# A transformer block on one core: TensorE's products walk their columns in chunks alternating between the row's two halves

### What does this kernel compute?

```python
g = jax.nn.sigmoid(gates.reshape(B, S, N_BRANCH, D_MODEL))          # "gate": h @ w_in, last columns
merged = (g[:, :, 0] * (y_a @ w_branch_a[l])                         # "branch"
          + g[:, :, 1] * (y_b @ w_branch_b[l])
          + g[:, :, 2] * (y_c @ w_branch_c[l]))
x = x + rms_norm(merged @ w_out[l], post_mix_norm[l])                # "out"
h2 = rms_norm(x, pre_ffn_norm[l])
gate, up = jnp.split(h2 @ w_ffn_in[l], 2, axis=-1)                   # "fg", "fu" (d_ff 2816); the last 256 columns of both: "fgu"
x = x + rms_norm((jax.nn.silu(gate) * up) @ w_ffn_out[l], post_ffn_norm[l])   # "down"
```

### What was edited?

In six kinds of blocks (`gate`, `branch`, `fg`, `fu`, `out`, `down`), a matmul's moving operand and its output are both viewed as (groups, two halves, c columns): c columns of the first half of the row, c of the second half, the next c of the first, and so on. Both are viewed alike, so every column meets its own sum. The row is 256 columns in gate, branch, fg and fu, and 512 in out and down. The other blocks, `fgu` among them, are not viewed so.

```diff
+WOVEN = {"gate": 32, "branch": 64, "fg": 16, "fu": 4, "out": 16, "down": 8}
...
+            def woven(name, ap):
+
+                c = WOVEN.get(name if name == "fgu" else name.rstrip("0123456789"))
+                if c is None:
+                    return ap
+                return ap.rearrange("p (two g c) -> p g two c", two=2, c=c)
...
-                                ins = pe.matmul(bank[bk][:, i * S:(i + 1) * S], w_[:, k, h * P:(h + 1) * P], x_[:, kt, :], start=first, stop=final,
+                                ins = pe.matmul(woven(name, bank[bk][:, i * S:(i + 1) * S]), w_[:, k, h * P:(h + 1) * P], woven(name, x_[:, kt, :]), start=first, stop=final,
                                                 skip_group_check=True)
...
-                        ins = pe.matmul(bank[bk][:, 0:w], lhs[:, kt, t * P:(t + 1) * P], rhs[:, k], start=first, stop=final)
+                        ins = pe.matmul(woven(name, bank[bk][:, 0:w]), lhs[:, kt, t * P:(t + 1) * P], woven(name, rhs[:, k]), start=first, stop=final)
```

### What does the profiler show before the change?

The page is one execution under the profiler, slowest core; times in us unless marked ns, Lnnn a source line. Parts: engine busy times, 40 slices in busy tenths (PEclk is TensorE's granted clock), DMA queues, the critical chain, the costliest instruction groups (busy, mean ns, idle before and its releaser), DMA issues.

```text
span 457.8 us, 8894 instructions
## 1 busy us (share of the span) xinstructions
PE 450.4 (98%) x3742; PEld 419.3 (92%) x3742; DVE 312.3 (68%) x416; ACT 246.7 (54%) x359; POOL 57.7 (13%) x76
## 2 busy tenths in 40 slices
PE   8999999999999999999999999999999999999994
PEld 7899998999789999999999888999999999888883
DVE  4676699999638767596559886876565565743532
ACT  6678487338476757544453463854445544443410
POOL 2721012566530100000000000000000000000000
PEclk9999999999999999999999999999999999999999
DMA  7998656544534454669766555655666576756202
GB/s 277 386 326 224 183 178 190 179 137 144 174 103 139 140 183 138 186 191 327 212 190 191 179 179 171 203 185 188 191 208 195 187 194 204 232 198 188 88 0 92
DMA packets 38615, 85.60 MB, mean 187 GB/s; under 512 B 3376, under 2 KB 4912, under 8 KB 38576
## 3 DMA queue, kind: packets, MB, share of 16 engines
q1 hardware_dynamic: 37856, 84.26, 58.3%
q10 hardware_dynamic: 720, 0.79, 0.5%
HBM read 83.79 MB, written 1.25 MB: 186 GB/s over the span
## 4 chain that ended last, share of the span: by engine, by line
PE 96%; DVE 1%; DMA 1%; ACT 1%; SPq 0%; issue 0%; DVEq 0%
PE bank L1485 58%; PE bank L1491 29%; PE bank L1658 1%; PE bank L1517 1%; DMA raw<-w_stream 1%; PE bank L1670 1%; PE bank L1698 1%; PE bank L1645 1%; PE bank L1625 1%; PE bank L1616 1%; DVE wl L861 1%; PE bank L1526 1%; PE bank L1562 0%; PE bank L1567 0%; PE bank L1564 0%; PE bank L1671 0%
## 5 line engine op out<-in xcount | busy, mean ns | idle before, releaser
L861 DVE TENSOR_TENSOR wl<-raw,wh 128x1024 fp32r<-128x1024 f32 (+1 forms) x150 | 186.0, 1270 | 32.0 <-ACT wh L537 31.9
L537 ACT ACTIVATE wh<-raw 128x1024 fp32r<-128x1024 f32 (+1 forms) x150 | 154.7, 1048 | 98.1 <-PE bank L1485 70.5
L1485 PE MATMUL bank<-hTh,wh 128*128 128x256 f32 x672 | 187.7, 279 | 0.0
L1485 PE MATMUL bank<-hTl,wh 128*128 128x256 f32 x672 | 185.7, 276 | 0.0
L1485 PE MATMUL bank<-hTh,wl 128*128 128x256 f32 x672 | 185.7, 276 | 0.0
L1485 PEld LDWEIGHTS bank<-hTh,wh 128*128 128x128 f32 x672 | 126.2, 188 | 1.1 <-issue 0.7
L1485 PEld LDWEIGHTS bank<-hTh,wl 128*128 128x128 f32 x672 | 126.2, 188 | 0.2
L1485 PEld LDWEIGHTS bank<-hTl,wh 128*128 128x128 f32 x672 | 126.1, 188 | 0.0
L1420 POOL TENSOR_TENSOR st<-st 128x1 f32<-128x1 f32 x4 | 2.2, 555 | 282.4 <-DVE st L1324 166.4
L1491 PE MATMUL bank<-wh,hTh 128*128 128x512 f32 (+1 forms) x88 | 34.3, 389 | 0.1
L1491 PE MATMUL bank<-wl,fTh 128*128 128x512 f32 x88 | 34.2, 389 | 0.0
(11 more groups left out here) (229 smaller groups left out, 557.8 us busy)
## 6 DMA issues: line engine op xcount, KB each, us to landing
raw<-w_stream SPq DMA_DIRECT2D x146, 512.0 KB, 4.0
raw<-w_stream SPq DMA_DIRECT2D x4, 328.0 KB, 7.1
x<-x_in SPq DMA_DIRECT2D x4, 256.0 KB, 4.6
raw<-w_stream SPq DMA_DIRECT2D x4, 256.0 KB, 4.7
bias<-bias_scratch SPq DMA_DIRECT2D x8, 128.0 KB, 5.8
x<-x_in SPq DMA_DIRECT2D x1, 1024.0 KB, 6.5
out<-mo SPq DMA_DIRECT2D x3, 256.0 KB, 2.1
post<-post_mix ACTq DMA_DIRECT2D x1, 512.0 KB, 8.3
```

What stands on the lines that cost most here:

```text
L537: did(act.activation(place(wh, u % SPLIT, u), place(raw, u % RING, u), ACT.Copy), high_done, u + 1 - EARLY)
L861: did(dve.tensor_tensor(place(wl, u % RING, u), place(raw, u % RING, u), place(wh, u % SPLIT, u).bitcast(F32), ALU.subtract), low_done, u ...
L1485: ins = pe.matmul(bank[bk][:, i * S:(i + 1) * S], w_[:, k, h * P:(h + 1) * P], x_[:, kt, :], start=first, stop=final, skip_group_check=True)
```

### What were the times without the change?

| what | value |
|---|---|
| time, median of 3 runs | 459.7 us (459.4 to 459.72) |
| span of the profiled execution, first to last instruction | 457.8 us |
| PE busy | 450.4 us (98%), 3742 matmuls |
| PEld (weight loads) busy | 419.3 us (92%) |
| DVE, ACT, POOL busy | 312.3, 246.7, 57.7 us |
| mean granted TensorE clock | 0.999 |
| chain of waits | PE 96%: L1485 58%, L1491 29% |
| longest wait of PE for another engine | 1.2 us (DVE, at the start) |
| DMA | 85.60 MB, mean 187 GB/s |

### What happened to the run time?

Slower: a run takes 4.1% more time than it did.

The changed kernel takes 478.32 us (median of 4 runs, 478.11 to 479.83) against 459.67 us (4 runs): ratio 1.0412, 95% interval 1.04 to 1.0425. It is slower by 18.65 us. The profiled execution of the changed kernel is the longest of its four (479.83 us); its first 14 us, ahead of every stage that the change touches, lasted about 1.5 us longer than in the profile before, so its span, and TensorE's busy time in it, overstate the cost by about that much.

What follows compares the result with a forecast made beforehand. The prediction took TensorE to bound the kernel and added 0 for the reordered addresses: 459.7 + 0 = 459.7 us, range 455 to 466.

Steps and rivals of the forecast that it cites:

- TensorE bounds the kernel where the change acts: Stretches where the change acts: no idle time, 40.00 us busy of 40 at granted clock 1.00; chain of waits 96% PE.
- any nanosecond per matmul counts in full: The 1,824 matmuls of 256 columns and 360 of 512, 286 us of the 459.7, all lie on the path.
- The change only reorders addresses, so it adds nothing (459.7 + 0): Six changed stages: matmul number, columns, weights, waits and transfers stay, only address order changes; added time 0; same 0.46.
- a matmul that reads runs of 1 to 16 columns has a record of 185 ns: At L1698: 185 ns against 199 ns at L1685, so no jump shows, though matmuls that short could hide one.
- The strongest other way: All six stages: one cycle for each of 64,128 chunk starts adds 26.7 us, giving 486 us; slower in all 0.27.
- A matmul's surplus of 16 to 21 cycles beyond its columns: Matmuls at 113 and 222 ns against 107 and 213; same at DMA shares 0.62 and 0.25, not contention another walk avoids.
- the opposite way: In the 2,184 changed matmuls: a walk saving five surplus cycles each gives 4.6 us, 455 us; faster in all 0.27.

### Why was the prediction wrong?

**The main cause.** Reading the moving operand woven, in chunks taken in turn from the two halves of its row, slows TensorE: with only the moving operand woven the kernel took 479.1 us (ratio 1.0408), with only the output columns woven 459.69 us (ratio 0.9995), against 459.77 us for the kernel before in the same session and 478.32 us for the full change. The loss is 13.6 ns for each of 480 matmuls in fu (chunks of 4 columns), 16.5 ns for each of 264 in down (8), 5.4 to 12.8 ns in gate (32), fg (16) and out (16), and 0.2 ns in branch (64); summed over the stages it is 18.7 us, the measured difference is 18.65.

**TensorE bounds the kernel where the change acts, and any nanosecond per matmul counts in full.** This held. The stretches are busy without a gap at a granted clock of 1.00 before and after, and 40 us of fg and fu hold 324 matmuls of 256 columns in place of 356.

**The change only reorders addresses, so it adds nothing (459.7 + 0).** This step failed: the term put at 0 measured 18.65 us. Same columns, same weights, same waits, yet the order in which the columns are read has a price of its own, once the unbroken run is 32 columns or shorter. At 64 columns it has none: 113.6 ns in branch, and with gate and out also set to 64, 113.8 and 227.2 ns.

**The evidence for it: a matmul that reads runs of 1 to 16 columns has a record of 185 ns, below 199 ns for 32 contiguous columns.** That row could not carry the step. It is the latency of a matmul of 16 columns, set beside one of 32. Read closer, the trace before has five groups of 64 such matmuls, with runs of 1, 2, 4, 8 and 16 columns; each group has a mean record of 185 ns and spreads its starts over 0.55 to 0.56 us, whatever the run. So no price shows there at all, neither in the latency nor in the starts, and yet 256 columns in chunks of 4 lost 13.6 ns: what 16 columns show did not carry over to a stream of 256. The prediction saw that so short a matmul might hide a jump, and still forecast no change.

**The strongest other way: one cycle for each chunk's start, 26.7 us, 486 us.** The direction and the place (the starts of chunks, most of it in fu and down) were right, the size was not. At the granted clock of 1.00, 2.4 GHz, fu pays 13.6 ns = 33 cycles for 64 chunks, about half a cycle each; gate pays 5.4 ns = 13 cycles for 8 chunks, 1.6 each; branch with 4 chunks pays next to none. A fixed price for each chunk was the wrong shape: each halving of the chunk below 32 adds a few nanoseconds, not twice as much. The chance given to it (0.27 for slower in all) and the upper end of 466 us were both too low for a walk that no row of the kernel before had measured on a long matmul.

**A matmul's surplus of 16 to 21 cycles beyond its columns is nothing that another walk could avoid.** This held as far as it was tried: no walk went below the plain one, and the opposite way (a walk that saves five of these cycles, 455 us) did not come. But the 21 was mis-sized: 90 records in 20 us counts the records that straddle the window's edges. From the starts, 512 columns take 226.8 ns = 544 cycles and 256 take 113.4 ns = 272. The surplus is 32 and 16 cycles, so it is no one price of a matmul. Nor is it a fixed share of the columns: the matmuls of 328 columns early in the trace before start 149.9 ns = 360 cycles apart, a surplus of 32 again. What sets it stays open.

### What carries over to other kernels?

Where TensorE is busy without a gap, the order in which the moving operand is read is itself on the critical path: keep it in long unbroken runs (here runs of 64 columns of 4 bytes cost nothing, runs of 32 cost 4 to 5% of a matmul), and if an order must be changed, change it on the output side, which cost nothing here. Read a matmul's pace from the starts of neighbours, not from the mean of its record or from a count in a short window. A row that measures a short instruction need not bound a long stream; where the decisive price has no row, the range has to cover the rival that needs it.

### What did the hardware show that was not expected?

Writing the output in chunks as short as 4 columns, back and forth between halves of the row, cost nothing: with the output alone woven the kernel took 459.69 us, ratio 0.9995 (0.9982 to 1.0008). The Trainium skill, "Advanced Engine Details and Errata", section Memory Cachelines, states that any non-contiguous PSUM pattern significantly slows matmuls and that pairs of consecutive elements should be contiguous. Here every chunk held at least two such pairs and no slowing was seen, so for this pattern the measurement decides.

Reading the moving operand in chunks of 4 columns (16 bytes) cost 13.6 ns of a matmul of 256 columns, and in chunks of 32 (128 bytes) still 5.4 to 5.9 ns. The same section of the Trainium skill states that SBUF has 16-byte lines and that two hits on a line absorb the access latency. By that rule every size of the change, a whole line or more to a chunk, would have run at the plain pace, and the trace does not agree.

The step counts as well as the run: with all even chunks of the row read first and then all odd ones the kernel took 471.31 us; chunks of 4 columns that skip 4 then cost 4.0 ns where the same chunks in far halves cost 13.6, while chunks of 32 that skip 32 cost 6.2 against 5.4. What in the read path sets the border between 64 and 32 columns, and why a short step is cheaper, these runs do not show; that stays open.
